# A two-layer block on one core: first output-projection tile moved into the end of the recurrence, weight splits moved to other engines, the last norm's root taken with tokens on partitions

## The diff under test

Tile 0 of the projection is issued in the 17th pass of the chunk loop: the first half of its 24 matmuls between the state product and the solve of the last chunk, the second half between the solve and that chunk's output. The product and update of the state that no chunk reads any more are gone. The high parts of the first four weight pieces are cast by ScalarE in chunks 11 to 14, and their low parts are made by GpSimd in chunks 12 to 15. The group norm of the second half comes one tile later, with scratch at another address, and the activations of the second half are split in another order. The residual for the first four feature tiles is fetched earlier. The sum of squares is taken with tokens on partitions, in four columns of one bank; root and reciprocal work on 128x4; four matmuls against the identity spread the result over the partitions into a PSUM bank, from which VectorE scales the output. For the first half the scaling is spread over tiles 11 to 14.

```diff
-def three_passes(pe, out, pairs):
+def three_passes(pe, out, pairs, part=(0, 99)):
...
+        if not part[0] <= i < part[1]:
+            continue
...
-    osq, oacc, rstd = (view_cp(k, 0), view_cp(k, 512)), (view_cp(k, 1024), view_cp(k, 1536)), view_cp(k, 2048)
-    root = view_cp(k, 2560)
+    osq, oacc = (view_cp(k, 0), view_cp(k, 512)), (view_cp(k, 1024), view_cp(k, 1536))
+    root, rstd = (view_cp(k, 2560, 4), view_cp(k, 2564, 4)), (view_cp(k, 2568, 4), view_cp(k, 2572, 4))
+    (rstd_done, rstd_0), (spread_mm, spread_0) = k.rstd_sems
+    spread_bank = (6, 5)
...
     def cc(i):
-        return KK[:, i % 2, cols(i // 4)]
+        return KK[:, i % 2, cols(0)] if i < 4 else low(3072 + i % 2 * HALF, HALF)
 
     def sq(i):
-        return KK[:, 2 + i % 2, cols(i // 4)]
+        return KK[:, 2 + i % 2, cols(0)] if i < 4 else low(4096 + i % 2 * HALF, HALF)
+
+    def mix_tiles(h):
+
+        return (0, 1, 2, 3, 4, 5, 6, 7) if h else (4, 5, 6, 7, 0, 1, 2, 3)
...
+            sp.wait_ge(bo_in, 4)
+            sp.dma_start(k3[:, :, cols(0)], part("mix_keep", 0)).then_inc(mix_in[0], 16)
+            sp.wait_ge(done, 4)
+            x_again(0)
+            sp.wait_ge(bo_in, 8)
+            sp.dma_start(k3[:, :, cols(1)], part("mix_keep", 1)).then_inc(mix_in[1], 16)
             sp.wait_ge(y_mm, C)
-            sp.wait_ge(s_ready, C)
-            kept = io["x_keep"].rearrange("p (t s) -> p t s", t=KT)
-            for (ts, h), (landed, _) in zip(((slice(0, 4), 0), (slice(4, 8), 0), (slice(0, 8), 1)), x_back):
-                sp.dma_start(k.xT[:, ts, cols(h)], kept[:, ts, cols(h)]).then_inc(landed, 16)
-                if (ts, h) == (slice(0, 4), 0):
-                    sp.dma_start(gate[1], part("gate_keep", 1)).then_inc(gate_in[1], 16)
+            sp.dma_start(gate[1], part("gate_keep", 1)).then_inc(gate_in[1], 16)
+            x_again(1)
+            x_again(2)
...
+                if i == 4:
+                    pe.wait_ge(y_read, C)
...
-            def project(n):
+            def project(n, part=(0, KT)):
                 h, m = plan[n]
-                tiles.may_fill(pe, n)
-                pieces.ready(pe, n)
+                if part[0] == 0:
+                    tiles.may_fill(pe, n)
+                    pieces.ready(pe, n)
+                    if n == 0:
+                        pe.wait_ge(zv_ready, C)
...
-                for i, t in enumerate((4, 5, 6, 7, 0, 1, 2, 3)):
+                for i, t in enumerate(mix_tiles(h)):
...
+                last = three_passes(pe, tiles.bank(n), pairs, part)
+                if part[1] == KT:
+                    last.then_inc(tiles.filled, 1)
 
             def total(h):
+
+                one = k.const("ones")[:, 0:1]
                 pe.wait_ge(acc_ready, 7 * (h + 1))
-                pe.matmul(k.bank(7), k.const("ones"), oacc[h], start=True, stop=False)
+                if h:
+                    pe.wait_ge(root_done, h)
+                for b in range(4):
+                    pe.matmul(k.bank(7)[:, b:b + 1], oacc[h][:, b * P:(b + 1) * P], one, start=b == 0, stop=False,
+                              skip_group_check=True)
                 pe.wait_ge(sq_ready, 8 * (h + 1))
-                pe.matmul(k.bank(7), k.const("ones"), osq[1], start=False, stop=True).then_inc(ss_done, 1)
+                for b in range(4):
+                    last = pe.matmul(k.bank(7)[:, b:b + 1], osq[1][:, b * P:(b + 1) * P], one, start=False, stop=True,
+                                     skip_group_check=True)
+                last.then_inc(ss_done, 1)
+
+            def spread(h):
+
+                pe.wait_ge(bonus_read, 8)
+                pe.wait_ge(ln_done, 8)
+                pe.wait_ge(rstd_done, rstd_0 + h + 1)
+                for b in range(4):
+                    last = pe.matmul(k.bank(spread_bank[h])[:, b * P:(b + 1) * P],
+                                     rstd[h][:, b:b + 1].to_broadcast((P, P)), ident, start=True, stop=True)
+                last.then_inc(spread_mm, 1)
...
             for c in range(C + 1):
                 if c < C:
                     inv_x(c, 0)
                     turn(c)
+                else:
+                    project(0, (0, 4))
                 if c >= 1:
                     solve(c - 1)
                 if c < C:
@@ -2629,8 +2672,8 @@
                     value_part(c)
                     inv_w(c, 1)
                 if c == C:
+                    project(0, (4, KT))
                     y_part(c - 1)
-                    state_product(c - 1)
...
-            pe.wait_ge(y_read, C)
-            pe.wait_ge(s_ready, C)
-            pe.wait_ge(done, 4)
-            for n in range(16):
+            for n in range(1, 16):
                 project(n)
-                if n < 4:
-                    mean(4 + n)
-                if 1 <= n < 5:
-                    variance(3 + n)
-                    bonus(3 + n)
+                if n < 5:
+                    mean(3 + n)
+                if 2 <= n < 6:
+                    variance(2 + n)
+                    bonus(2 + n)
                 if n == 9:
                     total(0)
+                if n == 10:
+                    spread(0)
             total(1)
+            spread(1)
...
-                a.activation(root, k.bank(7), ACT.Sqrt, bias=k.eps, scale=1.0 / D).then_inc(root_done, 1)
+                a.activation(root[h], k.bank(7, 4), ACT.Sqrt, bias=k.eps, scale=1.0 / D).then_inc(root_done, 1)
...
             for c in range(C + 1):
+                if 11 <= c < 15:
+                    pieces.split_ahead(a, 0, most=c - 10)
...
-                if 1 <= n < 5:
-                    square(3 + n)
                 if 2 <= n < 6:
-                    inverse_root(2 + n)
+                    square(2 + n)
+                if 3 <= n < 7:
+                    inverse_root(1 + n)
                 if n >= 1:
                     square_out(n - 1)
-                if 3 <= n < 7:
-                    split_hi(n - 3)
-                if n == 6:
-                    for i in range(4, 8):
-                        split_hi(i)
+                if n in (3, 4):
+                    split_hi(2 * n - 6)
+                    split_hi(2 * n - 5)
+                if 4 <= n < 8:
+                    split_hi(n)
...
-            def scale_out(h):
+            def inverse_out(h):
                 v.wait_ge(root_done, h + 1)
+                v.reciprocal(rstd[h], root[h]).then_inc(rstd_done, 1)
+
+            def scale_out(h, ts):
+                v.wait_ge(spread_mm, spread_0 + h + 1)
                 v.wait_ge(sq_ready, 8 * (h + 1))
-                step(v.reciprocal(rstd, root))
-                for t in range(KT):
-                    v.scalar_tensor_tensor(k.xT[:, t, cols(h)], k.xT[:, t, cols(h)], final_g[:, t:t + 1], rstd, ALU.mult,
-                                           ALU.mult).then_inc(out_ready, 1)
+                for t in ts:
+                    v.scalar_tensor_tensor(k.xT[:, t, cols(h)], k.xT[:, t, cols(h)], final_g[:, t:t + 1],
+                                           k.bank(spread_bank[h]), ALU.mult, ALU.mult).then_inc(out_ready, 1)
...
-                    if c == 15:
-                        pieces.split_ahead(v, 0)
-                else:
-                    next_state(c - 1)
-            for n in range(16):
+            v.wait_ge(k.hi_ready, pieces.base + 4)
+            for n in range(1, 16):
                 pieces.split_ahead(v, n)
-                if 1 <= n < 5:
-                    centre(3 + n)
                 if 2 <= n < 6:
-                    take_bonus(2 + n)
-                    finish(2 + n)
-                if n >= 1:
-                    take(n - 1)
+                    centre(2 + n)
+                if 3 <= n < 7:
+                    take_bonus(1 + n)
+                    finish(1 + n)
+                take(n - 1)
+                if n in (3, 4):
+                    split_lo(2 * n - 6)
+                    split_lo(2 * n - 5)
                 if 4 <= n < 8:
-                    split_lo(n - 4)
-                if n == 7:
-                    for i in range(4, 8):
-                        split_lo(i)
+                    split_lo(n)
                 if n == 10:
-                    scale_out(0)
+                    inverse_out(0)
+                if 11 <= n < 15:
+                    scale_out(0, (2 * n - 22, 2 * n - 21))
             take(15)
-            scale_out(1)
+            inverse_out(1)
+            scale_out(1, range(KT))
...
         @block.gpsimd
...
             for c in range(C):
                 if 8 <= c < 12:
                     bonus_in(c - 8)
+                if c >= 12:
+                    pieces.lower(g, c - 11)
                 if c >= 2:
                     g.wait_ge(x_mm[1], LEVELS * (c - 1))
                 chunk_levels(k, g, chunk, c, range(0 if c else 1, LEVELS))
```

(49 more changed lines are left out.)

## The program it belongs to

```python
def hybrid_layer(x, ...):
    ...
    o_nsa = o_nsa * jax.nn.silu(g_nsa.astype(jnp.float32))
    o_rwkv = rwkv7_mixer(rwkv_in, ...)          # recurrence, group norm per head, bonus
    o_rwkv = o_rwkv * jax.nn.silu(g_rwkv.astype(jnp.float32))
    mix = jnp.concatenate([o_nsa, o_rwkv], axis=-1).astype(x.dtype)
    return x + mix @ w_out                       # mix: 1024 x 1024, w_out: 1024 x 1024

def rms_norm_2(x, g):
    xf = x.astype(jnp.float32)
    y = xf * lax.rsqrt(jnp.mean(xf * xf, axis=-1, keepdims=True) + RMS_EPS)
    return (y * g.astype(jnp.float32)).astype(x.dtype)

def second_block(x, ...):
    ...
    return rms_norm_2(h, final_g)
```

## Baseline

| | |
|---|---|
| median of 3 executions | 2782.28 us (2778.04 to 2783.93) |
| the profiled execution, its own time | 2780.89 us |
| its span in the trace | 2779.1 us |
| granted TensorE clock, mean over the span | 0.979 of full speed |
| TensorE matmul busy | 2640.7 us, 95% |
| TensorE weight load busy | 2079.2 us, 75% |
| VectorE busy | 1431.7 us, 52% |
| ScalarE busy | 1043.8 us, 38% |
| GpSimd busy | 399.4 us, 14% |

### Profiler output for the unedited kernel

How to read it: one execution, slowest core, us unless ns; L and a number is a source line. 1 busy time by engine, 2 the same in 40 slices (tenths; PEclk the granted TensorE clock), 3 DMA queues, 4 the chain that set the end, 5 groups by cost and what they waited for, 6 DMA issues and landing times. The chain is left out here.

```text
span 2779.1 us, 43689 instructions
## 1 busy us (share of the span) xinstructions
PE 2640.7 (95%) x18134; PEld 2079.2 (75%) x18134; DVE 1431.7 (52%) x2287; ACT 1043.8 (38%) x1911; POOL 399.4 (14%) x351
## 2 busy tenths in 40 slices
PE   7999999999899999999999998989998999899988
PEld 4887777778678888888888777766776677788866
DVE  7355443335666333464334675345566546556765
ACT  2142223323345432354334444324444545344321
POOL 3311111100000000000000000111111100456544
PEclk9999999999999999999999999989999999999989
DMA  4200111134322222222222224431011242100032
GB/s 149 86 31 31 46 50 65 65 125 173 130 76 91 93 105 92 91 91 94 104 91 106 76 77 168 171 121 46 28 46 44 82 179 99 40 19 19 3 128 100
DMA packets 45941, 238.36 MB, mean 86 GB/s; under 512 B 4273, under 2 KB 4401, under 8 KB 24241
## 3 DMA queue, kind: packets, MB, share of 16 engines
q1 hardware_dynamic: 37968, 209.35, 21.1%
q10 hardware_dynamic: 7776, 26.22, 2.5%
HBM read 205.40 MB, written 30.15 MB: 85 GB/s over the span
## 5 line engine op out<-in xcount | busy, mean ns | idle before, releaser
L355 PE MATMUL ps<-parts,parts 128*128 128x512 f32 (+2 forms) x7896 | 1814.5, 390 | 40.3 <-DVE parts L676 13.0
L355 PEld LDWEIGHTS ps<-parts,parts 128*128 128x128 f32 x7896 | 1452.3, 190 | 395.0 <-issue 43.9
L336 DVE TENSOR_TENSOR parts<-ring,parts 128x1024 fp32r<-128x1024 f32 x240 | 296.9, 1241 | 272.8 <-ACT parts L320 271.9
L320 ACT CAST parts<-ring 128x1024 fp32r<-128x1024 f32 x240 | 249.4, 1043 | 200.4 <-PE ps L355 137.3
L336 POOL TENSOR_TENSOR parts<-ring,parts 128x1024 fp32r<-128x1024 f32 x64 | 159.5, 2498 | 475.9 <-DVE parts L320 475.9
L1875 POOL TENSOR_TENSOR phase_data<-phase_data,stream 128x512 f32<-128x512 f32 x12 | 16.8, 1402 | 1267.1 <-PE ps L1414 1267.1
L714 DVE TENSOR_TENSOR_SCAN stream<-stream 128x513 f32<-128x513 f32 (+3 forms) x96 | 93.6, 975 | 194.9 <-ACT stream L623 194.6
L1118 DVE TENSOR_TENSOR parts<-phase_data,parts 128x512 fp32r<-128x512 f32 (+1 forms) x110 | 76.9, 700 | 183.7 <-ACT parts L1049 169.6
L1600 ACT ACTIVATE stream<-stream,phase_data 128x640 f32<-128x640 f32 (+7 forms) x128 | 93.5, 731 | 105.5 <-DVE phase_data L1803 105.0
L320 DVE CAST parts<-ring 128x1024 fp32r<-128x1024 f32 x64 | 57.1, 903 | 78.4 <-PE ps L355 66.8
L1178 DVE TENSOR_TENSOR phase_data<-phase_data,ps 128x512 f32<-128x512 f32 x48 | 33.0, 687 | 119.0 <-PE ps L355 119.0
(11 more groups left out here) (321 smaller groups left out, 3003.8 us busy)
## 6 DMA issues: line engine op xcount, KB each, us to landing
ring<-in_weights SPq DMA_DIRECT2D x159, 1024.0 KB, 4.9
raw_keep<-phase_scratch SPq DMA_DIRECT2D x21, 256.0 KB, 2.0
normed<-gates_keep ACTq DMA_DIRECT2D x1, 4096.0 KB, 14.2
stream<-in_xT ACTq DMA_DIRECT2D x2, 2048.0 KB, 9.3
x_keep<-stream ACTq DMA_DIRECT2D x1, 4096.0 KB, 13.3
h_keep<-parts SPq DMA_DIRECT2D x1, 4096.0 KB, 18.0
parts<-h_keep SPq DMA_DIRECT2D x1, 4096.0 KB, 16.1
out_T<-stream SPq DMA_DIRECT2D x16, 256.0 KB, 2.1
```

Of the source, the lines that this page charges most:

```text
L320: cast(self.hi(p), self.whole(p)).then_inc(self.k.hi_ready, 1)
L336: g.tensor_tensor(self.lo(p), self.whole(p), self.hi(p).bitcast(F32), ALU.subtract).then_inc(self.k.lo_ready, 1)
L355: last = pe.matmul(out, a, b, start=i == 0 and a is ah and b is bh, stop=i == len(pairs) - 1 and a is al)
```

## On the chip

Run time stayed within half a per cent, down by 0.19%.

The changed kernel takes 2774.64 us in the median of 20 executions (2770.07 to 2781.01) against 2780.78 us (2775.98 to 2790.4) for the kernel before: a ratio of 0.9981 with a 95% interval of 0.9972 to 0.9989. It is faster by 5 to 6 us: 5.3 us by the ratio, 6.1 us by the medians. The forecast was 15 us less, and its range ended at 2774.0.

What follows compares the result with a forecast made beforehand. TensorE was taken to bound the last phase's projection. Terms: -14.3 (casts and tile 0), -2.6 (end), +0.9 (first half's narrow sums and spread), +1.0 (contention) = -15.0 us, giving 2767 us, between 2761 and 2774.

Steps and rivals of the forecast that it cites:

- VectorE's casts are off the path: Before the last chunk's combine: 6.78 us of four weight casts, for which TensorE waits, move away.
- 14.3 us from the casts and the woven tile: Last chunk: tile 0 starts at 2647.4, work ends about 2654.6 instead of 2668.9, saving 14.3 us, all on the path.
- The splits fit the idle time of GpSimd and ScalarE, with 1 us for contention: Chunks 11 to 15: low part 2.66 us fits GpSimd's 6.61 idle, cast 1.04 fits ScalarE's 2; 1 us allowed.
- From 2660.56 us on its tiles follow one another without a gap: Last phase, projection: TensorE bounds it from 2660.56 us on, its tiles running without a gap.
- 2.6 us at the end: Very end: reciprocal (3.35 us), root (0.69) and sum's matmuls (1.13) become small ones plus a 1.1 us spread, 2.6 less.
- The way to a slower kernel: Recurrence pays every split in full, 14.8 us, and VectorE loses 0.86 us a chunk: about 2785.5 us; slower given 0.02.

## Looking back

### Why the prediction was wrong

The main cause: the change gave back in the projection about 7 us (5.6 us in a second execution) of what it won ahead of it, because the earlier tiles ran into a weight block that was not there yet. The kernel gained 5 to 6 us instead of 15. With the residual's second half fetched two weight blocks later and nothing else altered, the stretch from tile 1 to the end of tile 15 fell from 102.1 and 103.5 us to 97.7, and the median from 2776.16 to 2772.14 us on the same chip. The intervals of these two times overlap a little; the stretch is the firmer sign, as it took 102.1 to 103.5 us in four profiled executions with the early fetch and 97.7 and 97.3 us in two with the later one.

From the weight splits in chunk 11 on, the two profiled executions differ by 4.4 us, where the forecast had 15.0. Of the 10.6 us between them, 7.0 lie in this stretch, 2.6 ahead of it (beyond the 1 us that the forecast had allowed there), and 0.9 at the end.

Point by point:

- **VectorE's casts are off the path: right.** The forecast said that the 6.78 us of casts ahead of the last chunk's solve, and the clock that fell behind them, would go. They did: tile 0 took two halves of 2.98 us instead of 8.32 us.
- **14.3 us from the casts and the woven tile: too high.** It put the start of tile 1 92.5 us after the level products of chunk 11 (the first common mark of the two traces, a group of GpSimd products); it came after 96.0. The distance from those products to the start of tile 1 fell by 11.6 us, of which 0.9 is a group-norm sum that only moved behind tile 1, so 10.7 us were won. Of the 3.6 missing, 1.0 went to the weight splits in two chunks (moved to chunks 3 to 7, they cost nothing), 1.0 to the distance from chunk 14 to chunk 15, 1.1 to a fall of the clock in this execution, and the rest, 0.5, mostly to halves of 2.98 us taken for 2.8.
- **The splits fit the idle time of GpSimd and ScalarE, with 1 us for contention: the size was right, 1.0 us, by luck.** GpSimd's low parts did fit. ScalarE's cast of 1.03 us did not: the forecast gave it 2 us of idle time, but at its place in chunks 11 and 12 ScalarE idles for 0.29 us, and its next copy came 0.55 and 0.47 us late. The two chunks grew by 0.51 and 0.43 us. Where the idle time at that place is 2.1 us, the cast cost nothing. The Trainium skill's page "GPSIMD Engine Reference", section Specifications, says that GpSimd and VectorE contend for SBUF when VectorE's instruction has two SBUF inputs. The trace shows no cost of that kind here: the delay is there 5 us before the low part begins.
- **"From 2660.56 us on its tiles follow one another without a gap": this is the step that failed.** It was read from the kernel before and carried over to tiles that start 11.6 us sooner. What kept that stretch full was the 15 us between the fetch of residual and gate (from 2660.55) and the request for the next weight block (2675.35). Counted from the level products of chunk 11, the fetch, which waits for the last chunk's output, comes only 2.4 us sooner in the changed kernel (96.1 us instead of 98.4), while tile 1 is full 11.4 us sooner (101.8 instead of 113.2); 6 us are left. The block took 12.2 us to land, where it had taken 4.8 before. VectorE stood for 10.2 us, its group norm for the second half came late, and TensorE idled 4.1 us in three tiles; after the last of the waits its granted clock was 0.60 and 0.55 of full speed in two stretches of 2 us. The stretch was to take 96.5 us (94.7 plus 0.9 for the moved sum and 0.9 for the narrow sums and the spread) and took 103.5.
- **How late a block comes is set by what is asked for ahead of it, which the forecast did not count.** The same 1 MB landed 12.2 us after its request behind 4 MB, 7.2 us behind 2 MB, and 4.8 us where 5 MB had been asked for 15 us ahead of it. In the first case the residual's last 2 MB landed at about 2677 and the block at 2679.4. The Trainium skill's page "DMA: Bandwidth & Descriptors", section "Issuing engines are not separate DMA queues", says that DMAs started by different engines end up on the same 16 engines and interleave. All transfers here are issued by SyncE, so no run shows whether another issuing engine would have helped.
- **2.6 us at the end: 1.5 to 2.4.** From the end of tile 15 to the first scaling it took 4.99 us instead of 6.67, and 4.3 to 5.2 in the other executions. The reciprocal went from 3.35 to 0.18 us and the root from 0.69 to 0.26 as thought. The four narrow matmuls that stand there for one wide one took as long as it (1.05 against 1.13), and the spread took 1.84 where the forecast had 1.1; in other executions it took 1.14 to 2.06, as the clock granted there differs (0.56 of full speed from 2768 to 2770 in the changed kernel's trace).
- **The way to a slower kernel**, every split paid in full by the recurrence for 14.8 us: it did not happen; two chunks paid 0.5 us each.
- **The rival that was missing.** The diff moved the fetches and the splits of the second half as well as tile 0. The forecast asked of each engine whether it was free, and of no buffer when it would be full.

Two checks on the cause. Putting the activation splits back into their old order left the block late (11.0 us) and the stretch at 103.2 us: the waits went from the group norm to the projection itself. And with the later fetch VectorE's turns were as long as ever (9.7 and 10.3 us against TensorE's 8.15 a tile) and did no harm. With the later fetch and the early splits together the stretch took 97.3 us and the kernel 2767.06 us, 10.6 us below the kernel before on that chip; two changes of order in what was already there brought back about half of the missing gain, though the times do not show that the early splits had a share in it.

What stays open: the level products of chunk 15 came 16.2 to 16.5 us after those of chunk 14 in four of the six profiled executions with the change, 17.9 us in one in which the clock fell there as well, and 15.3 us in the sixth, against 15.2 before. In the five slower ones TensorE idles 0.97 to 1.52 us in chunk 14, which the profile puts down to no release, shortly after the first 1 MB of the residual is fetched; in the sixth it does not, though the fetch is there too. Whether the fetch is the cause was not tried.

### What to carry to other kernels

When a stage is made to start sooner, its transfers do not move with it unless what they wait for moves too: write down for each buffer that the stage needs when its transfer is asked for and what is in the queues at that time, in the new order. A fetch that is needed eight tiles later should stand behind the weight block that is needed next. Idle time counts only at the place where the new instruction will stand: an engine that idles 2 us elsewhere in a chunk had 0.29 us where the cast was put. And a wait that an off-path engine takes is paid as a backlog; changing the order of its work only changes where the busy engine meets it.

### What the runs showed of the hardware

The granted clock of TensorE fell to half after short waits, though TensorE was busy before and after them. In the changed kernel, in stretches of 2 us (same columns as above):

```profile
2644.00:2646.00 2.00, 1.98 (x56) 1.70 (x54) 1.97 (x7) 0.81 (x3) 2.00 (x2) 1.00 0.06 12
2646.00:2648.00 2.00, 0.25 (x10) 0.11 (x4) 1.97 (x2) 0.00 (x0) 1.90 (x2) 1.00 0.00 0
2648.00:2650.00 2.00, 1.54 (x30) 1.57 (x32) 0.91 (x5) 0.53 (x2) 1.90 (x3) 0.70 0.00 0
2650.00:2652.00 2.00, 2.00 (x39) 1.85 (x36) 1.20 (x5) 0.27 (x1) 1.35 (x1) 0.50 0.00 0
2652.00:2654.00 2.00, 1.87 (x40) 1.62 (x39) 1.64 (x5) 0.27 (x1) 0.00 (x0) 0.95 0.65 188
```

A wait of 2.2 us for VectorE, which is in every one of these kernels, is followed here by some 3 us at 1.2 GHz instead of 2.4. In the second profiled execution of the very same kernel, and in the one with the early splits, the same wait left the clock at full speed. Over the six profiled executions with the change, the distance from chunk 15's level products to tile 0 was 18.6 us in the three in which the clock fell and 17.5 to 17.6 in the three in which it did not. So a wait of this size costs 1.1 us more in some executions than in others, and a difference of a microsecond between two traces of a recurrence like this one means little.

A reciprocal on VectorE took 3.35 us over 128x512 and 0.18 us over 128x4, while the multiplications beside it took 0.69 us over 128x512.
